# A band attention whose softmax sums are applied to the gate instead of to the weights, in an eight-core encoder block

### Which function is being tuned?

```python
logits = einsum('bcqhgd,bcshd->bchgqs', qc, kb) * Dh ** -0.5 - slopes * dist   # 8 heads, 2 key heads
p   = softmax(concatenate([logits, sink], -1), -1)[..., :WK]
yb  = einsum('bchgqs,bcshd->bcqhgd', p, vb)
yb  = (yb * silu(zb)) @ w_o_swa
merged = sigmoid(ga) * ya + sigmoid(gb) * yb
x   = x + gate * (merged @ w_out)
```

### What does the change do?

The exponentials are no longer multiplied by the inverse of their sums. They are turned and multiplied with the values as they are. The inverse sums of both blocks (128 queries x 16) are turned by one transpose, copied by ScalarE, spread over the 64 channels of each head by eight matmuls with a matrix of zeros and ones, and multiplied into `Z`, the gate of branch B, by VectorE. The exponentials are made in halves, by key head, and those of the second block come after the first weight split. Unit 6's merge gate joins the two whose sigmoid is taken later, and that late sigmoid moves from unit 6 to unit 9. VectorE makes the low parts of units 7 and 8 later within its stage.

```diff
@@ -1332,7 +1332,7 @@
         yh = room("y_hi", [P, KT, T], F32R)
         khl = room("khl2", [P, 2 * GH, 2, HD])
         spread, o_low = room("spread", [2 * FOX_H, 2, FW // P, P]), room("o_low2", [HD, GH, P])
-        ones, denT = (room(n, [P, P]) for n in ("ones3", "denT"))
+        ones, denT, sumT = (room(n, [P, P]) for n in ("ones3", "denT", "sumT"))
         sinks = room("sinks", [P, SWA_H])
         top, sums, sink = (room(n, [P, 2, SWA_H]) for n in ("top", "exp_sums", "sink_exp"))
         ps_p = [psum(f"p{k}", [P, 2, T]) for k in range(NPJ)]
@@ -1344,7 +1344,7 @@
         p_done, p_read, made = sem("p"), sems("pread", NPJ), sem("made")
         k_hi, k_lo, turned, out_act, out_dve, v_hi, v_lo = (sem("k" + n) for n in ("hi", "lo", "turn", "oa", "od", "vhi", "vlo"))
         den_turned, den_copied, den_spread, y_scaled = (sem("d" + n) for n in ("turn", "copy", "spread", "y"))
-        scored, biased, top_done, exp_done, sink_done, sums_done, p_scaled = (sem("s" + n) for n in ("sc", "bias", "top", "exp", "sink", "sum", "p"))
+        scored, biased, top_done, exp_done, sink_done, sum_step = (sem("s" + n) for n in ("sc", "bias", "top", "exp", "sink", "sum"))
         p_turned, ph_done, pl_done, pv_done, o_copied, o_read = (sem("p" + n) for n in ("turn", "hi", "lo", "pv", "oc", "or"))
         sig_done, z_done, yz_done, yh_done, yl_done, gate_done, late_gates = (sem("y" + n) for n in ("sig", "z", "yz", "hi", "lo", "gate", "late"))
         m_done, mh_done, ml_done = (sem("m" + n) for n in ("m", "h", "l"))
@@ -1354,6 +1354,8 @@
 
 
         G_KEYS, G_HALO = 2, 3
+        S_INVERSE, S_TURNED, S_COPIED, S_SPREAD, S_APPLIED = range(1, 6)
+        LATE_GATES = (AT_SCORE + 1, AT_SCORE + 2, AT_WEIGH)
         HEADS = [2 * GH, 2 * GH, 2 * KV_H, KV_H]
         by_heads = lambda ap: ap.rearrange("p t (h d) -> p t h d", d=HD)
         source_of = lambda g: by_heads([slots[:, 1], slots[:, 2], slots[:, SLOT_KV, :, 0:KW], slots[:, SLOT_HALO, 0:1, 0:KW]][g])
@@ -1511,7 +1513,7 @@
             def turn_weights(e):
 
                 b, kv = e // 2, e % 2
-                pe.wait_ge(p_scaled, b + 1)
+                pe.wait_ge(exp_done, e + 1)
                 pe.wait_ge(y_scaled, 1)
                 for side in range(2):
                     g = 2 * e + side
@@ -1554,9 +1556,24 @@
                         mm = nc.tensor.matmul(ps_t[n // 2][:, n % 2 * 2 + b, :], spread[:, b, n, :], denT[0:2 * FOX_H, :], start=True, stop=True)
                 mm.then_inc(den_spread, 1)
 
+            def turn_swa_sums():
+                pe.wait_ge(sum_step, S_INVERSE)
+                nc.tensor.transpose(ps_s[0][0:2 * SWA_H, 0:P], sums.rearrange("p b h -> p (b h)"), ident[:]).then_inc(sum_step, 1)
+
+            def spread_swa_sums():
+                pe.wait_ge(sum_step, S_COPIED)
+                for n in range(SW // P):
+                    for b in range(2):
+                        mm = nc.tensor.matmul(ps_s[n // 2][:, (n % 2 * 2 + b) * P:(n % 2 * 2 + b + 1) * P], spread[:, b, n, :], sumT[0:2 * SWA_H, :], start=True, stop=True)
+                mm.then_inc(sum_step, 1)
+
+            def spread_and_weigh():
+                spread_swa_sums()
+                weigh(3)
+
             MIDWAY = {AT_TURN_K: spread_sums, AT_SCORE + 1: lambda: score(0, 1), AT_SCORE + 2: lambda: score(1, 1),
                       AT_WEIGH: lambda: turn_weights(0),
-                      AT_WEIGH + 1: lambda: weigh_and_turn(1), AT_WEIGH + 2: lambda: weigh(3)}
+                      AT_WEIGH + 1: lambda: weigh_and_turn(1), AT_WEIGH + 2: spread_and_weigh}
             nc.tensor.transpose(ps_o[0:2 * FOX_H, 0:P], den.rearrange("p b h -> p (b h)"), ident[:]).then_inc(den_turned, 1)
             for u in range(UNITS):
                 unit(u)
@@ -1575,9 +1592,11 @@
                     weigh_and_turn(0)
                 elif u == AT_WEIGH + 1:
                     weigh_and_turn(2)
+                    turn_swa_sums()
                 elif u == U_OUT:
 
                     pe.wait_ge(made, 1)
+                    pe.wait_ge(sum_step, S_APPLIED)
                     pe.wait_ge(g_added, KT)
                     for n in range(2):
                         mm = nc.tensor.matmul(ps_s[n][:], ones[:], g_sum[:, n * COLS:(n + 1) * COLS], start=True, stop=True)
@@ -1612,18 +1631,17 @@
                 nc.scalar.activation(KS[:, :, blocks, :].rearrange("p g t n -> p t g n"),
                                      ps_t[g - G_KEYS][:, 0:HEADS[g], :].rearrange("p (t g) n -> p t g n", g=KV_H), ACT.Copy).then_inc(out_act, 1)
 
-            def exponentials(b):
+            def exponentials(b, kv):
                 act.wait_ge(top_done, b + 1)
-                for h in range(SWA_H):
+                for h in range(GH * kv, GH * (kv + 1)):
                     e = nc.scalar.activation(sc[b][:, h, :], sc[b][:, h, :], ACT.Exp, bias=top[:, b, h:h + 1], accum_out=sums[:, b, h:h + 1])
                 e.then_inc(exp_done, 1)
-                nc.scalar.activation(sink[:, b, :], sink[:, b, :], ACT.Exp).then_inc(sink_done, 1)
-
-            def scaled(b):
-                act.wait_ge(sums_done, b + 1)
-                for h in range(SWA_H):
-                    p = nc.scalar.activation(sc[b][:, h, :], sc[b][:, h, :], ACT.Copy, scale=sums[:, b, h:h + 1])
-                p.then_inc(p_scaled, 1)
+                if kv == 1:
+                    nc.scalar.activation(sink[:, b, :], sink[:, b, :], ACT.Exp).then_inc(sink_done, 1)
+
+            def sums_out():
+                act.wait_ge(sum_step, S_TURNED)
+                nc.scalar.activation(sumT[0:2 * SWA_H, :], ps_s[0][0:2 * SWA_H, 0:P], ACT.Copy).then_inc(sum_step, 1)
 
             def silu(n):
                 if n:
@@ -1667,11 +1685,12 @@
                 if u == AT_TURN_K + 1:
                     keys_out(G_KEYS)
                 elif u == AT_WEIGH:
-                    scaled(1)
-                    gs = gates[:, 8:12, :]
-                    act.wait_ge(gate_done, 6)
+                    weights_hi(0)
+                    exponentials(1, 0)
+                elif u == AT_WEIGH + 3:
+                    gs = gates[:, 2 * LATE_GATES[0]:2 * LATE_GATES[-1] + 2, :]
+                    act.wait_ge(gate_done, U_O)
                     nc.scalar.activation(gs, gs, ACT.Sigmoid).then_inc(late_gates, 1)
-                    weights_hi(0)
                 elif u == AT_WEIGH + 1:
                     low_part(1)
                     weights_hi(2)
@@ -1683,7 +1702,7 @@
                     silu(2 * u)
                     silu(2 * u + 1)
                 if u < U_O:
-                    merge_gate(u, ACT.Copy if u in (AT_SCORE + 1, AT_SCORE + 2) else ACT.Sigmoid)
+                    merge_gate(u, ACT.Copy if u in LATE_GATES else ACT.Sigmoid)
                 elif U_O + 2 <= u < U_OUT:
                     for product in range(2):
                         n = 2 * (u - U_O - 2) + product
@@ -1702,16 +1721,16 @@
                     keys_out(G_HALO)
                     branch_hi(0)
                 elif u == AT_SCORE + 1:
-                    exponentials(0)
-                elif u == AT_SCORE + 2:
-                    scaled(0)
-                    exponentials(1)
+                    exponentials(0, 0)
+                    exponentials(0, 1)
                 elif u == AT_WEIGH:
                     low_part(0)
                     weights_hi(1)
+                    exponentials(1, 1)
                 elif u == AT_WEIGH + 1:
                     low_part(2)
                     weights_hi(3)
+                    sums_out()
 
         @block.vector
         def _(dve):
@@ -1755,12 +1774,19 @@
                     steps.settle(nc.vector.tensor_tensor(sink[:, b, :], sinks[:], t, ALU.subtract))
                     nc.vector.tensor_scalar(t, t, -1.0, None, ALU.mult).then_inc(top_done, 1)
 
-            def sums_of(b):
-                dve.wait_ge(exp_done, b + 1)
-                dve.wait_ge(sink_done, b + 1)
-                s = sums[:, b, :]
-                steps.settle(nc.vector.tensor_tensor(s, s, sink[:, b, :], ALU.add))
-                nc.vector.reciprocal(s, s).then_inc(sums_done, 1)
+            def sums_of_both():
+                dve.wait_ge(exp_done, 4)
+                dve.wait_ge(sink_done, 2)
+                steps.settle(nc.vector.tensor_tensor(sums[:], sums[:], sink[:], ALU.add))
+                nc.vector.reciprocal(sums[:], sums[:]).then_inc(sum_step, 1)
+
+            def apply_sums():
+                dve.wait_ge(sum_step, S_SPREAD)
+                for n in range(2):
+                    ks = slice(KT // 2 + 2 * n, KT // 2 + 2 * n + 2)
+                    applied = nc.vector.tensor_tensor(Z[:, ks, :], Z[:, ks, :], ps_s[n][:].rearrange("p (a t) -> p a t", t=T), ALU.mult)
+                steps.settle(applied)
+                dve.sem_inc(sum_step, 1)
 
             def weights_lo(e):
                 for side in range(2):
@@ -1795,10 +1821,11 @@
```

(10 more changed lines are left out.)

### What does the profiler show before the change?

How to read it: one execution, slowest core, us unless ns; L and a number is a source line. 1 busy time by engine, 2 the same in 40 slices (tenths; PEclk the granted TensorE clock), 3 DMA queues, 4 the chain that set the end, 5 groups by cost and what they waited for, 6 DMA issues and landing times. The chain is left out here.

```text
span 572.5 us, 10035 instructions; the slowest of 8 cores (567.3 to 572.5 us)
## 1 busy us (share of the span) xinstructions
PE 486.1 (85%) x3401; PEld 447.6 (78%) x3401; DVE 344.3 (60%) x520; ACT 290.6 (51%) x557; POOL 36.5 (6%) x31
## 2 busy tenths in 40 slices
PE   0289989999999999966996698799989995599597
PEld 0278978899999999854996698799989885498596
DVE  3587676556463343456564877877467754577652
ACT  1192425555463546555574556766674455843310
POOL 0000000000000000310106101111300000000000
PEclk9999999999999999995897989999989897699789
DMA  7998321253331231123274031301775532325301
GB/s 221 324 321 293 114 72 38 76 159 126 119 111 39 77 106 38 34 84 92 63 149 113 0 113 39 112 21 56 256 276 157 192 138 75 110 74 177 155 19 56
DMA packets 24750, 68.66 MB, mean 120 GB/s; under 512 B 2074, under 2 KB 12762, under 8 KB 21482
## 3 DMA queue, kind: packets, MB, share of 16 engines
q1 hardware_dynamic: 24700, 68.01, 37.6%
HBM read 62.64 MB, written 1.18 MB: 111 GB/s over the span
## 5 line engine op out<-in xcount | busy, mean ns | idle before, releaser
L304 PE MATMUL bank<-WK_hi,x_hi 128*128 128x512 f32 x128 | 52.5, 411 | 6.0 <-DVE WV_lo L613 6.0
L313 PEld LDWEIGHTS bank<-WV_hi,x_hi 128*128 128x128 f32 x256 | 47.3, 189 | 9.9
L313 PE MATMUL bank<-WV_lo,x_hi 128*128 128x264 f32 (+1 forms) x256 | 51.8, 284 | 0.0
L313 PE MATMUL bank<-WV_hi,x_hi 128*128 128x264 f32 (+1 forms) x256 | 51.8, 284 | 0.0
L313 PE MATMUL bank<-WV_hi,x_lo 128*128 128x264 f32 (+1 forms) x256 | 51.6, 283 | 0.0
L306 PE MATMUL bank<-WK_hi,x_lo 128*128 128x512 f32 x128 | 50.8, 397 | 0.0
L305 PE MATMUL bank<-WK_lo,x_hi 128*128 128x512 f32 x128 | 50.5, 394 | 0.0
L1722 DVE TENSOR_TENSOR U_lo<-raw,U_hi 128x2048 fp32r<-128x2048 f32 x15 | 34.3, 2289 | 11.6 <-ACT U_hi L1592 9.8
L1435 PE MATMUL t_p<-hH,U_hi 128*128 128x256 f32 x128 | 39.6, 309 | 0.0
L313 PEld LDWEIGHTS bank<-WV_hi,x_lo 128*128 128x128 f32 x256 | 39.5, 189 | 0.0
L1180 DVE TENSOR_TENSOR Plo<-bank,Phi 128x512 fp32r<-128x512 f32 x48 | 31.7, 686 | 12.9 <-ACT Phi L1058 10.9
(11 more groups left out here) (298 smaller groups left out, 1352.9 us busy)
## 6 DMA issues: line engine op xcount, KB each, us to landing
raw<-in_w_units SPq DMA_DIRECT2D x16, 1024.0 KB, 6.1
w_ada<-in_w_ada SPq DMA_DIRECT2D x16, 512.0 KB, 11.4
x_row<-in_x_rows SPq DMA_DIRECT2D x16, 512.0 KB, 3.7
x_raw<-in_x_blocks SPq DMA_DIRECT2D x14, 512.0 KB, 4.6
unit_raw<-in_w_units SPq DMA_DIRECT2D x7, 1024.0 KB, 5.9
w_raw<-in_w_in SPq DMA_DIRECT2D x8, 512.0 KB, 18.8
w_gate<-in_w_ada SPq DMA_DIRECT2D x8, 512.0 KB, 4.2
Ka<-K SPq DMA_DIRECT2D x7, 512.0 KB
```

The lines of the kernel that those rows point to most:

```text
L304: nc.tensor.matmul(out, hi, WKh[:, k, :], start=k == 0, stop=False)
L313: mm = nc.tensor.matmul(out, x, w[:, k, cols], start=first and k == 0, stop=last and k == KT - 1)
```

### What were the times without the change?

| | |
|---|---|
| time, median of 3 | 575.05 us (574.75 to 575.23) |
| profiled execution, its time | 574.04 us |
| profiled execution, span of the slowest core (1) | 572.5 us |
| spans of the 8 cores | 567.3 to 572.5 us |
| granted TensorE clock, mean, of the 8 cores | 0.94 to 0.955 |
| busy on core 1: TensorE, VectorE, ScalarE, GpSimd | 486.1, 344.3, 290.6, 36.5 us |
| DMA, mean over the span | 120 GB/s |

### Faster or slower?

The kernel now needs 2.6% less time.

The kernel takes 559.91 us (559.41 to 561.26, 4 runs) against 575.14 us before, measured beside it. The ratio is 0.9737, with a 95% interval of 0.9716 to 0.9757: 15.2 us less, 14.0 to 16.3 by the interval. The prediction was 562.0 us (557.5 to 567.0). In some executions, whatever the kernel, the cores of one die show a lower granted clock and the time is some per cent longer; they are left out of all times and ratios here.

A forecast was written before the change was run, and what follows sets the result against it. The prediction put everything on TensorE's path: 5.9 + 6.5 of waits + 5.0 of clock - 1.0 - 1.2 of added work - 2.2 of new waits = 13.0 us off, so 562.0 us, range 557.5 to 567.0.

The forecast's parts named there:

- The two waits: TensorE's waits, 5.9 us for the first block's scaled weights and 6.5 us for the first turned weights' low parts, both go.
- new waits: Allowance of 2.2 us, as ScalarE does half the second block's exponentials, a weight split and the table load between the turns.
- The clock: Slow clock behind both waits goes: 5.76 us of TensorE work at 0.59 and 5.19 at 0.50 speed up, 5.0 us off.
- the second wait: TensorE's 6.5 us wait goes because table load and gates no longer stand between the exponentials and the weights' copies.
- The added work: One transpose and eight small matmuls, about 1.0 us, and two VectorE multiplications, 1.2 us, in the second branch's chain.
- The way to the other side: ScalarE and VectorE set the stretch's pace, TensorE's waits reappear, its clock stays low: 577 us; slower was given 0.04.

### Why the prediction came out right, and where its steps missed

**Main cause.** In the stretch from ScalarE's copy of unit 5's gates to VectorE's first product with branch A's gates, 45.4 us before and 30.9 us after, TensorE no longer stands still behind ScalarE. Before, it waited 5.9 us for the scaled weights of the first block and 6.5 us for the first split weights; after, its longest wait is 1.4 us. The clock, 0.59 and 0.50 in two 6 us stretches behind those waits, stays at 1.00. These 14.4 us are the gain within its interval: the whole kernel went from 575.14 to 559.91 us, ratio 0.9737 (0.9716 to 0.9757).

**The two waits: right in sum.** The forecast counted 12.4 us for them, and both went. In their place stands one of 1.4 us before the third weighing, where 2.2 us of new waits had been allowed: this term was too large by 0.8 us. (The wait before the second product of unit 9 fell too, from 1.4 to 0.7 us, but only since the added matmuls fill it; without them it was 1.5 us.) ScalarE makes half of the exponentials between two weight splits, and TensorE doesn't wait for it there:

```profile
473.69 0.60 ACT L1654 ACTIVATE gates<-t_p 128x512 f32<-128x512 f32 x1 [2.33 <-PE t_p L1439]
474.56 1.92 ACT L1611 ACTIVATE U_hi<-raw 128x2048 fp32r<-128x2048 f32 x1 [0.27 <-ACT gates L1654]
477.01 1.09 ACT L1664 ACTIVATE Shi<-t_t 128x512 fp32r<-128x512 f32 x2 [0.53 <-PE t_t L1524]
477.98 0.51 ACT L1637 ACTIVATE sc<-sc,top 128x256 f32<-128x256 f32 x1
...
489.63 1.28 ACT L1654 ACT_TABLE_LOAD   x1 [0.98 <-PE t_p L1439]
...
505.09 1.47 ACT L1693 ACTIVATE gates<-gates 128x1536 f32<-128x1536 f32 x1
```

The high parts of the first turned weights (`Shi`, 477.01) start as soon as the first turned bank is there, ahead of the exponentials, and the first weighing doesn't wait; the table load (489.63) now stands in unit 7's gate and the late gates (505.09) in unit 9. The 1.4 us that are left have a chain of their own, on VectorE:

```profile
487.02 2.29 DVE L1741 TENSOR_TENSOR U_lo<-raw,U_hi 128x2048 fp32r<-128x2048 f32 x1 [1.73 <-ACT U_hi L1611]
...
490.10 1.29 DVE L1797 TENSOR_TENSOR Slo<-t_t,Shi 128x512 fp32r<-128x512 f32 x2
```

A unit's low part waits 1.73 us for its high part, which ScalarE makes right behind the second half of the exponentials, and so the low parts of the weights (`Slo`) come late. With the exponentials put back ahead of the first split this wait was not there. The Trainium skill, "ScalarE: Activation LUTs", section "What ACT_TABLE_LOAD costs", gives about 1283 ns for the load itself; the trace agrees, 1.28 us in both kernels.

**The clock: right.** The forecast took 5.0 us for work that ran at 0.59 and 0.50. TensorE's busy time in the stretch fell by 2.7 us (32.36 to 29.69) although 2.3 us of matmuls were added, so 5.0 us came from the clock. With the band's sums left out altogether, the stretch shows the same 216 matmuls as before, and they took 27.4 us at full clock in place of 32.36: again 5.0 us. A pause of 6.8 us put before the first turn of the kernel after made the stretch 8.9 us longer, with the clock at 0.53 behind it. The 2.1 us over the pause are what an idle time costs behind its end. The Trainium skill, "TensorE: Matmul & The Clock Gate", Part 1, says that TensorE's clock has a lower default level and that activity releases the upper one; the traces agree, 0.50 or near it behind each long wait.

**What removed the second wait: the reason was too narrow.** The forecast said that it would go since the table load and the gates no longer stand ahead of the weight split. They are 2.3 us of it. With the unscaled weights alone, in the old order, the first wait went but TensorE waited 7.9 us before the first weighing, and the kernel took 568.9 us. Put on that kernel one by one, VectorE's new order (scores and maxima ahead of the low part of unit 7) cut the wait to 4.4 us and the stretch from 38.8 to 35.3; the late gates in unit 9, with the table load out of unit 6, cut it to 2.0 us and the stretch to 32.8, or 34.3 on cores whose clock fell; the second block's exponentials in halves behind the first split took the rest, to 30.9. Taken in this order, VectorE's move is worth 3.5 us, no less than either of the others; it stood in the diff and was not in the sum. The total was right because the traces showed how much waiting there was to lose, not because each mover was named; that the whole of the second wait went was in this part luck.

**Scaling or order.** With scaled weights and the new order the kernel took 566.2 us, stretch 36.1; with unscaled weights and the old order 568.9 us, stretch 38.8. Alone, the order is worth 9.3 us of the stretch and the unscaled weights 6.6; on top of the other, 7.8 and 5.1. Both are needed for the 14.4: the order takes work from in front of the splits, and the algebra takes 16 operations from the queue of the engine that holds the chain.

**The added work: mis-sized in both terms, and 0.7 us too large together.** Forecast were 1.0 us for nine small matmuls, by a row of transposes, and 1.2 us for VectorE's multiplications, together 2.2. The nine take 2.3 us of TensorE, 1.3 more than forecast: each plain float32 matmul shows as two records where a transpose shows as one, and the kernel before had the same eight matmuls for branch A, 16 records in about 2 us, which was the row to read. Yet without the whole path the stretch was only 1.5 us shorter, since TensorE would have waited for VectorE there (1.5 us in place of 0.7). VectorE's multiplications take 1.28 us, about the size forecast, but the whole path costs less than TensorE's share alone, so they are not a term beside it. That the two errors partly cancel is luck. With the 0.8 us of new waits they make, but for 0.1, the 1.4 us by which the forecast of 13.0 us falls short of the stretch's 14.4.

**The bill.** 5.9 + 6.5 of waits, 0.7 of the shorter one, 5.0 of the clock, less 1.4 of the new wait and 2.3 of added matmuls, make 14.4 us, which is the difference of the stretch; the other 0.8 us of the 15.2 are not assigned and lie within the interval. The way to the other side, that the new queue order would make ScalarE and VectorE the pace, did not come: neither engine is busy for the whole stretch after (22.67 and 26.27 of 31.7 us).

### What carries over to other kernels?

When TensorE waits for a chain on one slow engine, write down every piece that stands in that engine's queue ahead of the wait's end, and on the engine that feeds it: each that can be done later shortens the wait, a sigmoid and its table load by about their own length here (2.4 us for 2.3), work for units to come by what it takes and what it waits for itself (3.5 us for an operation of 2.29), and a linear factor such as a softmax's inverse sum can be applied where there is slack. Price the time behind a long wait too, by the granted clock of the rows that follow it. Price a new operation by the same operation elsewhere in the trace, not by one that only looks alike.

### What did the runs show of the hardware that was not expected?

- The clock's answer to a like wait differs from core to core. Behind 1.4 us it stayed at 1.00 (before and after). With all exponentials of the second block ahead of the first weight split, it fell behind a wait of 2.0 us on cores 1, 4 and 5 (to 0.50 on core 1) and stayed at 1.00 on cores 0, 6 and 7, and the stretch was 34.3 us with the fall and 32.8 without. In the kernel with scaled weights and the new order it was 0.58 behind a wait of 2.1 us. So a wait of 2 us can cost 3.5. Behind the longer wait of 4.4 us, which the late gates ahead of the first split leave and which has the same length on all cores, the clock was back at 1.00 on core 1 in the 6 us from 488 and at 0.78 on core 3, whose stretch was 1.5 us longer: how long the low clock lasts differs too.
- Eight plain float32 matmuls of 128 columns with 16 rows take 2.05 us from the first start to the last end, as 16 records; eight float32 transposes of 128 by 128 take 1.03 to 1.04 us by the same measure, as 8 records, both at full clock. (The 0.87 us of the forecast is what eight transposes hold of the chain, without the part that overlaps the next matmul.)
